# Exponentials as a step of their own, uv read before the second latent scores, memory preparation moved forward

## What was changed

Four things are done. The exponentials leave the "S" step on ACT and become a step "exp", which in the second forget group and the second latent group stands behind both "PT" steps, and so behind the copy that ACT makes in the first. In the bank plan the scores' banks now count as read at "exp" and no longer at "S". Both "mem" steps and the forget scores get other places among the vf pieces. "take uv" stands before the second latent scores and no longer behind them.

```diff
-STEPS += ... + gemm("vf", 0, 1) + take("kf1") + gemm("vf", 1, 3) + [("S", FOX, 0)]
-STEPS += gemm("vf", 3, 4) + [("mem", 0)] + gemm("vf", 4, 5) + [("S", FOX, 1), ("PT", FOX, 0)] + gemm("vf", 5, 6) + [("PT", FOX, 1)]
-STEPS += gemm("vf", 6, 7) + [("mem", 1)] + gemm("vf", 7) + take("vf") + gemm("uk", 0, 1) + [("krT",), ("ckv row",)] + attend(FOX, 0)
+STEPS += ... + gemm("vf", 0, 1) + take("kf1") + gemm("vf", 1, 2) + [("mem", 0)]
+STEPS += gemm("vf", 2, 3) + [("S", FOX, 0), ("exp", FOX, 0)] + gemm("vf", 3, 4) + [("mem", 1)] + gemm("vf", 4, 5) + [("S", FOX, 1)]
+STEPS += [("PT", FOX, 0), ("PT", FOX, 1), ("exp", FOX, 1)] + gemm("vf", 5) + take("vf") + gemm("uk", 0, 1) + [("krT",), ("ckv row",)]
...
-STEPS += [("PV out", FOX)] + gemm("uv", 0, 1) + [("mixT", FOX), ("ssq", FOX), ("S", MLA, 0)] + gemm("uv", 1) + [("S", MLA, 1)]
-STEPS += take("uv") + [("PT", MLA, 0), ("PT", MLA, 1)] + gemm("wof", 0, 2) + [("mem stats",)] + attend(MLA, 0) + attend(MLA, 1)
+STEPS += take("uk") + [("PV out", FOX)] + gemm("uv", 0, 1) + [("mixT", FOX), ("ssq", FOX), ("S", MLA, 0), ("exp", MLA, 0)]
+STEPS += gemm("uv", 1) + take("uv") + [("S", MLA, 1), ("PT", MLA, 0), ("PT", MLA, 1), ("exp", MLA, 1)] + gemm("wof", 0, 2)
+STEPS += [("mem stats",)] + attend(MLA, 0) + attend(MLA, 1)
...
@@ plan()
         elif step[0] == "PV out":
             read_at[("PV", step[1])] = n
+        elif step[0] == "exp":
+            read_at |= {("S", *step[1:], j): n for j in range(2)}
...
@@ ScalarE
-                elif kind == "S":
+                elif kind == "exp":
                     for j in range(2):
-                        key = (*step, j)
+                        key = ("S", *step[1:], j)
                         i = 2 * step[2] + j
                         s = softmax_number(step[1], i)
                         act.wait_ge(*taken(key, "DVE"))
```

More of the change, by code:

```diff
@@ L93 @@
 STEPS += gemm("qf", 0, 4) + [("forget halves",)] + take("uq") + gemm("qf", 4) + take("qf") + gemm("kf1", 6, 7) + [("qfT",)]
-STEPS += [("cum",)] + gemm("kf1", 7) + [("qnT",), ("qrT",)] + gemm("vf", 0, 1) + take("kf1") + gemm("vf", 1, 3) + [("S", FOX, 0)]
-STEPS += gemm("vf", 3, 4) + [("mem", 0)] + gemm("vf", 4, 5) + [("S", FOX, 1), ("PT", FOX, 0)] + gemm("vf", 5, 6) + [("PT", FOX, 1)]
-STEPS += gemm("vf", 6, 7) + [("mem", 1)] + gemm("vf", 7) + take("vf") + gemm("uk", 0, 1) + [("krT",), ("ckv row",)] + attend(FOX, 0)
-STEPS += [("PT", FOX, 2)] + attend(FOX, 1) + [("PT", FOX, 3)] + gemm("uk", 1) + attend(FOX, 2) + attend(FOX, 3) + take("uk")
-STEPS += [("PV out", FOX)] + gemm("uv", 0, 1) + [("mixT", FOX), ("ssq", FOX), ("S", MLA, 0)] + gemm("uv", 1) + [("S", MLA, 1)]
-STEPS += take("uv") + [("PT", MLA, 0), ("PT", MLA, 1)] + gemm("wof", 0, 2) + [("mem stats",)] + attend(MLA, 0) + attend(MLA, 1)
+STEPS += [("cum",)] + gemm("kf1", 7) + [("qnT",), ("qrT",)] + gemm("vf", 0, 1) + take("kf1") + gemm("vf", 1, 2) + [("mem", 0)]
+STEPS += gemm("vf", 2, 3) + [("S", FOX, 0), ("exp", FOX, 0)] + gemm("vf", 3, 4) + [("mem", 1)] + gemm("vf", 4, 5) + [("S", FOX, 1)]
+STEPS += [("PT", FOX, 0), ("PT", FOX, 1), ("exp", FOX, 1)] + gemm("vf", 5) + take("vf") + gemm("uk", 0, 1) + [("krT",), ("ckv row",)]
+STEPS += attend(FOX, 0) + [("PT", FOX, 2)] + attend(FOX, 1) + [("PT", FOX, 3)] + gemm("uk", 1) + attend(FOX, 2) + attend(FOX, 3)
+STEPS += take("uk") + [("PV out", FOX)] + gemm("uv", 0, 1) + [("mixT", FOX), ("ssq", FOX), ("S", MLA, 0), ("exp", MLA, 0)]
+STEPS += gemm("uv", 1) + take("uv") + [("S", MLA, 1), ("PT", MLA, 0), ("PT", MLA, 1), ("exp", MLA, 1)] + gemm("wof", 0, 2)
+STEPS += [("mem stats",)] + attend(MLA, 0) + attend(MLA, 1)
 STEPS += gemm("wof", 2) + [("PT", MLA, 2)] + take("wof") + gemm("mk", 0, 1) + [("PT", MLA, 3)] + attend(MLA, 2) + [("mem row",)]
```

## The computation

```python
def _forgetting_attention(q, k, v, log_f):
    ...
        s = jnp.einsum('bqhd,bkhd->bhqk', qb, k).astype(jnp.float32) * scale
        s = s + (cum_q.transpose(0, 2, 1)[:, :, :, None] - cum_k[:, :, None, :])
        s = jnp.where(_causal_mask(i, seq), s, -jnp.inf)
        p = jax.nn.softmax(s, axis=-1).astype(v.dtype)
        return jnp.einsum('bhqk,bkhd->bqhd', p, v)
...
def _memory_cross_attention(xn, mem, mem_g, w_mq, w_mkv, w_mo):
    ...
    kv = (_rmsnorm(mem, mem_g) @ w_mkv).reshape(b, m, H_MEM, 2 * MEM_HD)
```

## Where the time went without the edit

| what | value |
|---|---|
| time, median of 3 runs | 226.14 us (225.94 to 226.23) |
| time of the profiled execution | 225.73 us |
| its span, slowest core (core 7) | 224.2 us |
| spans of the 8 cores | 221.8 to 224.2 us |
| PE busy | 212.2 us (95%) |
| DVE busy | 89.0 us (40%) |
| ACT busy | 77.1 us (34%) |
| GpSimd busy | 39.1 us (17%) |
| HBM read and written | 62.36 and 0.26 MB |

### Its profile

One profiled execution on the slowest core, in us unless ns is written; L12 is line 12 of the kernel. 1 busy time (PEld: TensorE's weight loads), 2 busy tenths in 40 slices (PEclk: granted clock), 3 DMA queues, 4 the chain that ended last, 5 costly groups with the idle time before them and its releaser, 6 DMA issues.

```text
span 224.2 us, 4380 instructions; the slowest of 8 cores (221.8 to 224.2 us)
## 1 busy us (share of the span) xinstructions
PE 212.2 (95%) x1382; PEld 145.5 (65%) x1382; DVE 89.0 (40%) x163; ACT 77.1 (34%) x157; POOL 39.1 (17%) x61
## 2 busy tenths in 40 slices
PE   6899999999999998998999999989999999999980
PEld 2699988867877686865599677775333334466860
DVE  2689944863825556645356263211101001010101
ACT  3877444453717294225335222120130010400001
POOL 7799703500010415010101100000000000000000
PEclk9999999999999999999999999997999999999995
DMA  4899999999999999475999999999999999999001
GB/s 96 257 299 297 320 314 338 341 335 337 288 342 331 322 311 256 148 224 157 312 323 308 245 364 334 326 354 312 313 327 300 348 349 336 340 319 319 35 0 47
DMA packets 20821, 62.90 MB, mean 281 GB/s; under 512 B 2496, under 2 KB 4928, under 8 KB 20800
## 3 DMA queue, kind: packets, MB, share of 16 engines
q1 hardware_dynamic: 20624, 62.11, 86.2%
q0 software_dynamic: 176, 0.52, 1.1%
HBM read 62.36 MB, written 0.26 MB: 279 GB/s over the span
## 4 chain that ended last, share of the span: by engine, by line
PE 88%; ACT 3%; issue 3%; DMA 2%; DVE 1%; SPq 0%; ACTq 0%; DVEq 0%
PE bank L1282 37%; PE bank L1274 13%; PE bank L1276 12%; PE bank L1275 12%; PE bank L1289 5%; PE bank L1508 2%; DMA first_nat<-in_w 2%; PE bank L1479 2%; ACT w_halves L765 1%; PE bank L1567 1%; PE bank L1474 1%; DVE vf L1062 1%; PE bank L1296 1%; ACT vf L821 1%; PE bank L1551 0%
## 5 line engine op out<-in xcount | busy, mean ns | idle before, releaser
L993 DVE SCALAR_TENSOR_TENSOR w_halves<-w_raw,gains,w_halves 128x512 fp32r<-128x512 f32 (+2 forms) x37 | 27.9, 775 | 22.3 <-ACT w_halves L765 22.0
L765 ACT ACTIVATE w_halves<-w_raw,gains 128x512 fp32r<-128x512 f32 (+2 forms) x37 | 22.6, 632 | 10.9 <-PE bank L1276 7.1
L1274 PE MATMUL bank<-w_halves,xt 128*128 128x296 f32 (+1 forms) x64 | 23.2, 362 | 1.1 <-DVE w_halves L993 1.1
L1275 PE MATMUL bank<-w_halves,xt 128*128 128x296 f32 (+1 forms) x64 | 22.6, 354 | 0.0
L1276 PE MATMUL bank<-w_halves,xt 128*128 128x296 f32 (+1 forms) x64 | 22.6, 353 | 0.0
L650 POOL TENSOR_TENSOR stat<-stat,neg_half 128x1 f32<-128x1 f32 (+3 forms) x8 | 5.7, 718 | 81.9 <-DVE stat L1238 38.1
L1113 DVE SCALAR_TENSOR_TENSOR hidden<-bank,stat,silu 128x512 f32<-128x512 f32 (+1 forms) x3 | 2.1, 706 | 33.7 <-PE bank L1282 33.7
L1274 PEld LDWEIGHTS bank<-w_halves,xt 128*128 128x128 f32 x64 | 12.7, 199 | 3.8 <-issue 2.4
L1282 PE MATMUL bank<-w_raw,h_t 128*64 128x512 f32 (+1 forms) x64 | 14.2, 574 | 0.0
L1275 PEld LDWEIGHTS bank<-w_halves,xt 128*128 128x128 f32 x64 | 12.7, 198 | 1.4
L1276 PEld LDWEIGHTS bank<-w_halves,xt 128*128 128x128 f32 x64 | 12.6, 198 | 1.3
(11 more groups left out here) (281 smaller groups left out, 410.6 us busy)
## 6 DMA issues: line engine op xcount, KB each, us to landing
w_raw<-in_w SPq DMA_DIRECT2D x49, 512.0 KB, 16.3
late_x<-in_w SPq DMA_DIRECT2D x19, 512.0 KB, 9.6
w_raw<-in_w SPq DMA_DIRECT2D x10, 384.0 KB, 12.2
x_raw<-in_xt SPq DMA_DIRECT2D x8, 256.0 KB, 7.0
late_km<-in_w SPq DMA_DIRECT2D x4, 512.0 KB, 10.7
late_vm<-in_w SPq DMA_DIRECT2D x4, 512.0 KB, 12.8
first_x_raw<-in_w SPq DMA_DIRECT2D x3, 512.0 KB, 17.8
late_mem<-in_w SPq DMA_DIRECT2D x3, 512.0 KB, 10.6
```

The costliest lines, as they stand in the source:

```text
L765: act.activation(halves(n)[0], raw(n), ACT.Copy, scale=gains[:, g:g + 1]).then_inc(w_hi, 1)
L993: dve.scalar_tensor_tensor(lo, raw(n), gains[:, g:g + 1], hi.bitcast(F32), ALU.mult, ALU.subtract).then_inc(w_lo, 1)
L1274: pe.matmul(dst, lhs[0], rhs[0], start=first, stop=False, skip_group_check=True)
L1275: pe.matmul(dst, lhs[0], rhs[1], start=False, stop=False, skip_group_check=True)
```

## Forecast, written ahead of the run

TensorE was taken to bound the kernel where the change acts. Waits of 0.8 + 1.0 us and about 0.2 us more gave 226.1 - 2.0 = 224.1 us; with 0.1 us allowed, 224.2 us, within 223.1 to 225.7 us.

## On the chip

Faster: a run takes 1.2% less time than it did.

| | before | after |
|---|---|---|
| time, median of 6 runs | 225.97 us (225.66 to 226.23) | 222.93 us (222.09 to 225.68) |
| time of the profiled execution | 225.73 us | 223.06 us |
| its span, slowest core | 224.2 us (core 7) | 221.5 us (core 0) |
| spans of its 8 cores | 221.8 to 224.2 us | 219.3 to 221.5 us |
| PE busy | 212.2 us | 209.9 us |

The ratio after to before is 0.9877, 95% interval 0.9847 to 0.9907: 2.8 us less, within 2.1 to 3.5. The medians differ by 3.0 us.

A forecast was written before the change was run, and what follows sets the result against it.

The forecast's parts named there:

- TensorE bounds this stretch: Where the change acts, TensorE is busy nearly throughout; vector engines cost time only where it meets something they have not released.
- The first wait: Transposes of kr_parts at 87.59 us: 0.8 us idle, ended by vf copies on DVE; earlier memory steps remove it.
- The second wait: First wof product at 106.25 us: 1.0 us idle, ended by an exponential on ACT; taking a uv bank removes it.
- The allowance of 0.1 us: Ahead of the first wof product: 0.1 us allowed for a rest of its wait, making 224.1 us into 224.2 us.
- Sum: 1.8 us of waits and 0.2 us more: Both TensorE waits, 0.8 + 1.0 us, plus about 0.2 us from matmuls without a restart and forget transposes together.
- the restart: On TensorE: matmuls again follow each other without one; with forget transposes standing together, worth about 0.2 us.
- The step that failed: Behind 106 us TensorE waits for weights nowhere, so the gain lasts to the end: 226.1 - 2.0 = 224.1 us.
- The slower ending: Ahead of the first scores, TensorE waits about 1 us for split halves at several vf pieces: about 227 us; slower 0.09.

## Looking back

### Why the prediction was right in its mechanism and 1 us short

The main cause of the outcome is two waits of TensorE that are gone: 1.00 us ahead of the transposes of kr_parts and 1.06 us ahead of the first product with the output weights (wof), together 2.06 us on each of the eight cores. The medians differ by 3.0 us and the ratio stands for 2.8 us (interval 2.1 to 3.5); the predicted gain was 1.9 to 2.0 us. The measured 222.93 us lies 0.2 us below the range that was forecast, 223.1 to 225.7 us, around 224.2 us. Taken from the 226.14 us that the forecast started from, the measured ratio gives 223.4 us, inside it.

**TensorE bounds this stretch, and only its waits count.** Right. It is idle in no other place between the first forget scores and the last matmul that the change altered: from the first wof product to the last matmul both kernels take 110.4 to 110.5 us, but for one core.

**The first wait: DVE did the second memory subtraction ahead of the vf copies, and moving the memory steps frees them.** Here a mechanism was missed. It is right as a way to remove it (memory steps alone: the stretch fell from 21.61 to 20.67 us), incomplete as a cause. With the memory steps at their old places and all else changed it fell just as far, to 20.61 us. In the kernel before, three things lie in a row on core 7. ACT, after the third forget exponential, stood still until TensorE had done the second transposes, because the fourth writes the buffer that they read:

```profile
76.36 0.19 ACT L771 ACTIVATION_READ_ACCUMULATOR probs<-bank,neg_max 128x1 f32 x1
78.71 0.69 ACT L771 ACTIVATE probs<-bank,neg_max 128x512 f32<-128x512 f32 x1 [2.15 <-PE bank L1289]
79.39 0.59 ACT L928 ACTIVATE probs_t<-bank 128x512 f32<-128x512 f32 x1
79.86 1.33 ACT L765 ACTIVATE w_halves<-w_raw,gains 128x512 fp32r<-128x512 f32 x2
```

The next weight splits began 13.9 us after the first scores (65.98 us), and 11.3 us in the changed kernel. What freed ACT is that the second transposes now stand right behind the first: with the exponentials put back directly behind the scores and the transposes left together, the splits began after 11.6 us, and with the memory steps alone moved, the transposes still apart, after 13.9 us. ACT did not take them ahead of the exponential that waited. The Trainium skill says the same of such queues (TensorE: Matmul & The Clock Gate, section "Architectural detail: the array is 16× 32×32, not 1× 128×128"): ACT and DVE work strictly first in, first out; this trace agrees.

Then came the memory copy and subtraction, and then a DVE split that took 1.78 us where most took 0.75, while GpSimd summed the memory squares. DVE and GpSimd on core 7 of the kernel before:

```profile
82.33 0.75 DVE L993 SCALAR_TENSOR_TENSOR w_halves<-w_raw,gains,w_halves 128x512 fp32r<-128x512 f32 x1
82.99 1.22 DVE L1186 TENSOR_TENSOR mem_t<-first_km,mem_t 128x1024 fp32r<-128x1024 f32 x1
84.12 1.78 DVE L993 SCALAR_TENSOR_TENSOR w_halves<-w_raw,gains,w_halves 128x512 fp32r<-128x512 f32 x1
...
83.23 2.13 POOL L724 TENSOR_TENSOR sq<-sq 128x512 f32<-128x512 f32 x1 [7.78 <-ACT sq L910]
```

It looks as if the two engines held each other up. The split ended at 85.90 us, 0.54 us behind the GpSimd sum (85.36 us). Beside the first memory slab, where the sum took 1.37 us, a split that began inside it took 1.36 us and not 0.75, and ended 0.55 us behind it. The longer sum of 2.13 us had itself begun inside the memory subtraction, 0.98 us before that ended. The Trainium skill (SBUF — State Buffer, section "SBUF: two separate sides") describes it as an exclusive lock on a port pair that both share, when the DVE instruction has two SBUF inputs and the GpSimd one reads SBUF; the 1.78 against 0.75 us fits. It was not isolated by a run.

The vf copies so ended 21.25 us after the first scores, past the 20.6 us at which TensorE wanted the bank. They ended after about 18.9 us in the changed kernel, after 18.9 with the memory steps back, and after 19.0 with the memory steps alone moved. So either the earlier memory steps or the new order of transposes and exponentials was enough. Whether the transposes alone would have been, with the memory steps late, was not run.

**The second wait: wof took a bank of the second latent scores, held until an exponential, and will take a uv bank.** Right. The prediction gave two reasons together: score banks held longer, and uv freed before those scores. Each alone does it: 17.60 us with uv read late but the exponentials as their own step, 17.60 us the other way round, against 18.66 us before. With uv read earlier as the only edit it was 17.62 us. In each of these kernels the plan gives wof the bank of the third uv result; in the kernel before it gave a bank of the second latent scores. The allowance of 0.1 us for a rest of this wait was not needed. A use that it did not name: with the exponentials in front of ACT's copy, the latent product with the values waits 0.2 us. This is what the step of its own adds once uv is read early.

**Sum: 1.8 us of waits and 0.2 us more.** The size was right inside the cores, 2.0 forecast and 2.06 measured. The two idle times were 0.78 and 0.97 us, so the rest is 0.31 us. About 0.2 us of it is the restart: where TensorE does not wait, the transposes of kr_parts begin 0.15 us before the record of the matmul ahead of them ends, and the wof product 0.06 us before. Another 0.06 us came only with the forget transposes together (20.61 us against 20.67).

**The step that failed: that the measured time moves by just this sum.** The time is that of the slowest of eight cores, and this moved 0.7 us more by the ratio and 1.0 us more by the medians. With the interval beginning at 2.1 us, the surplus is hardly clear of noise. In the profiled execution of before the slowest core had lost 1.7 us at a lower clock that no other core had there; in the changed one the slowest was a core that started its scores 1.4 us later than the mean. The traces give neither to the change. The late start was there by 8.6 us, ahead of every reordered step, and a loss of 1.7 us showed in the changed kernel too when it was run again. With both waits gone in the same way, but the memory steps at their old places or uv read late, the medians fell by 1.7 and 2.2 us (ratios 0.9909 and 0.9899, that is 2.1 and 2.3 us), with intervals reaching from 1.2 to 2.9 us. Run again, the changed kernel had core spans 2.0 us under those of before.

So 2.06 us are shown as the change's own. The rest of the first comparison is most likely chance in which core is last and how late it is, but this stays open. No second ratio of the whole change was had: run again, it had only one execution that can be compared whole, and that took 226.16 us, no less than the kernel before. And with the memory steps alone moved the kernel gained 1.9 us (1.2 to 2.7) where its stretches had become only 0.96 us shorter, which no trace explains either.

**The slower ending, split halves missing for the vf pieces,** did not occur: no matmul of that stretch waits for a split in the changed kernel, and on the slowest core the way from TensorE's early wait for weights to the first scores took 58.38 us, against 58.29 us in the kernel before.

### What to carry to other kernels

When a wait ends on an engine that is mostly idle, follow that engine's queue back until it stood still itself: here the vf copies were late because ACT had been parked 2.2 us in an instruction that had to wait for transposes standing further down TensorE's queue. Bringing those transposes forward set it free; the changed kernel also puts the instruction behind a copy that is ready sooner, which was not tried by itself here. A plan that gives out PSUM banks by the earliest planned release must count a bank as held until its last reader in the step order, or it gives out the bank that in fact comes free last. Judge edits of 1 us by distances between the same instructions within each core, which repeated here within 0.02 us, and not by the slowest core alone.

### What the runs showed of the hardware

The granted clock fell on one core and not on others that had run the same instructions. On core 7 of the kernel before it went to a mean of 0.72 over 152 to 156 us, after waits of 0.29 and 0.28 us near 148 to 151 us; core 6 had the same two waits and stayed at 1.00. From 151 to 154 us core 7 was at 0.50, the lower level of 1.2 GHz. The fall cost 1.7 us.

```profile
148.22 2.21 PE L1567 MATMUL bank<-probs_t,mv 128*128 128x64 f32 x16 [0.29 <-ACT mv L832]
150.72 1.89 PE L1282 MATMUL bank<-w_raw,mo_t 128*64 128x256 f32 x8 [0.28 <-issue]
...
147.86 2.21 PE L1567 MATMUL bank<-probs_t,mv 128*128 128x64 f32 x16 [0.29 <-ACT mv L832]
150.35 1.08 PE L1282 MATMUL bank<-w_raw,mo_t 128*64 128x256 f32 x8 [0.28 <-issue]
```

The first two lines are core 7, the last two core 6: the same eight matmuls took 1.89 us and 1.08 us. About the same loss showed on one core of three of the variants, and on one core of the changed kernel when it was run again. Each time the fall came right behind the second of the same two waits, between 148 and 151 us. So it comes and goes under either order of the earlier work.
